# A window-attention loop with modulation, projections and gating beside it: other places for the extra work, and jobs split around the transposes

### Which function is being tuned?

```python
_modulation(cond, w, b) = split(silu(cond) @ w + b, 6)      # w is 1024 x 6144 for each of 2 layers
q = rope(h @ w_in[:, :512]);  k = rope(...);  v = ...       # 8 query heads, 2 key heads, 64 wide
s_loc = where(|qpos - kpos| <= 128, q k^T / 8, -1e30)       # blocks of 128 queries, 3 blocks of keys
s_ctx = q kc^T / 8                                          # 256 context keys
p = softmax(concat(s_loc, s_ctx, sink));  o = p @ concat(v, vc)
u, gv = gelu(h @ w_in[:, 768:1280]), gelu(h @ w_in[:, 1280:])   # spatial gating
```

### What was edited?

1. The q jobs of it 1 and 2 move to rounds 5, 9, 12, 15, 19 and 22 (from 3, 7, 11, 12, 16 and 20). Those of it 3 stay.
2. A batch of modulation is one entry of `first`: all 8 chunks in one round, 2, 7, 11, 14 and 17. SyncE issues the chunks that take the place of these 8 in the same round.
3. Gates 0 to 9 are in rounds 20 to 30, with two in rounds 22 and 25, the others in rounds 32 to 39, with two in 35 and 37. The splits of q weights are in rounds 1, 13 and 23; those of gate weights in 18, 19 and 31, where 31 has four parts.
4. In a round that has an entry in `first` (`late`), TensorE does six eighths of the job ahead of the transposes and two eighths behind them. A batch is done wholly ahead of them. VectorE does `normalise(n)` and `mod_rows` ahead of `evacuate(n - 1)`, and ScalarE `exps(n)` and `high` ahead of `evacuate(n - 1)`. In the other rounds the order is as it was.

What is computed, and the number of instructions of each kind, stay the same.

```diff
-    q_slot = {(1, 0): 3, (1, 1): 7, (1, 2): 11, (2, 0): 12, (2, 1): 16, (2, 2): 20, (3, 0): 25, (3, 1): 29, (3, 2): 31}
+    q_slot = {(1, 0): 5, (1, 1): 9, (1, 2): 12, (2, 0): 15, (2, 1): 19, (2, 2): 22, (3, 0): 25, (3, 1): 29, (3, 2): 31}
...
-    parts = ((0, 3), (3, 6), (6, KT))
-    batch_slot = {1: 0, 2: 4, 3: 8, 4: 13, 5: 17}
-    for b, n in batch_slot.items():
-        for i, (lo, hi) in enumerate(parts):
-            first[n + i] = ("mod", b, lo, hi)
-        second[n + 2] = ("turn", b)
-    gates = [22, 23, -23, 24, -25, 26, 27, 28, -29, 30] + [32, 33, 34, -34, 35, 36, 37, -37, 38, 39]
+    for b, n in ((1, 2), (2, 7), (3, 11), (4, 14), (5, 17)):
+        first[n], second[n] = ("mod", b), ("turn", b)
+    gates = [20, 21, -22, 23, 24, -25, 26, 27, 28, 30] + [32, 33, 34, 35, -35, 36, 37, -37, 38, 39]
...
-    q_splits = {1: 1, 11: 2, 21: 3}
-    gate_splits = {20: (0, 1), 21: (2, 3), 30: (4, 5), 31: (6, 7)}
+    q_splits = {1: 1, 13: 2, 23: 3}
+    gate_splits = {18: (0, 1), 19: (2, 3), 31: (4, 5, 6, 7)}
...
-    chunk_slot = lambda i: batch_slot[i // KT + 1] + i % KT // 3
+    chunk_slot = lambda i: {1: 2, 2: 7, 3: 11, 4: 14, 5: 17}[i // KT + 1]
...
             for n in range(N + 1):
-                if n:
+                late = n in first
+                if n and not late:
                     evacuate(n - 1)
                 if n < N:
                     exps(n)
                 if n in parted_at:
                     high(parted_at[n])
+                if n and late:
+                    evacuate(n - 1)
...
             for n in range(N + 1):
+                late = n in first
                 if n < N:
                     maxima(n)
+                if late and n < N:
+                    normalise(n)
+                if n in first and first[n][0] == "mod":
+                    mod_rows(first[n][1])
                 if n:
                     evacuate(n - 1)
-                if n < N:
+                if not late and n < N:
                     normalise(n)
...
+                f = first.get(n)
+                if f:
+                    beside_free(before)
+                    before = f
+                    if f[0] == "q":
+                        job(f[1], 0, KT - 2)
+                    elif f[0] == "gate":
+                        gating(f[1], 0, KT - 2)
+                    else:
+                        modulation(f[1])
                 if n:
                     turn(n - 1)
...
+                if f and f[0] == "q":
+                    job(f[1], KT - 2, KT)
+                elif f and f[0] == "gate":
+                    gating(f[1], KT - 2, KT)
                 if n:
                     products(n - 1)
```

More of the change, by code:

```diff
@@ L612, in stage_window @@
     bank_of = lambda g: k.bank[g % 4] if g < HEAD else BESIDE
-    rotated_at = {n + 1: f[1] for n, f in first.items() if f[0] == "q" and turned(f[1])}
+    rotated_at = {n + 1: g for n, (x, g) in ((n, f) for n, f in first.items() if f[0] == "q") if turned(g)}
     parted_at = {n + 1: g for n, g in rotated_at.items()}
@@ L694, in beside @@
             def beside(f):
-                kind, i = f[0], f[1]
+                kind, i = f
                 if kind == "gate":
@@ L715, in _ @@
                         chunk(i)
-                if n in first and first[n][0] == "mod" and first[n][3] == KT:
+                if n in first and first[n][0] == "mod":
                     b = first[n][1]
@@ L979, in _ @@
             for n in range(N + 1):
+                late = n in first
                 if n < N:
                     maxima(n)
+                if late and n < N:
+                    normalise(n)
+                if n in first and first[n][0] == "mod":
+                    mod_rows(first[n][1])
                 if n:
                     evacuate(n - 1)
-                if n < N:
+                if not late and n < N:
                     normalise(n)
-                if n in first and first[n][0] == "mod" and first[n][3] == KT:
-                    mod_rows(first[n][1])
                 if n in parted_at:
@@ L1053, in gating, with modulation @@
                     x.then_inc(s_gproj, 1)
-            def modulation(b, begin, end):
-                for kt in range(begin, end):
+            def modulation(b):
+                for kt in range(KT):
                     i = KT * (b - 1) + kt
```

### What does the profiler show before the change?

One profiled execution on the slowest core, in us unless ns is written; L12 is line 12 of the kernel. 1 busy time (PEld: TensorE's weight loads), 2 busy tenths in 40 slices (PEclk: granted clock), 3 DMA queues, 4 the chain that ended last, 5 costly groups with the idle time before them and its releaser, 6 DMA issues. The chain is left out here.

```text
span 3111.7 us, 40486 instructions
## 1 busy us (share of the span) xinstructions
PE 2801.6 (90%) x15572; PEld 2292.9 (74%) x15572; DVE 1369.3 (44%) x2155; ACT 879.0 (28%) x1669; POOL 517.7 (17%) x359
## 2 busy tenths in 40 slices
PE   5999993969999999999947999999697999999993
PEld 2666773758888888888836888888576888888882
DVE  3475536553333333333382555555563333333336
ACT  4243323332112121121133443434332222122211
POOL 0000002332212111121130000000032221222214
PEclk6999996989999999999968999999898999999996
DMA  6574215431101011010132111100342111111113
GB/s 218 189 299 159 69 54 183 142 116 34 47 27 54 27 40 40 27 54 27 41 125 83 35 48 36 41 28 15 122 122 75 54 54 40 40 54 54 43 51 108
DMA packets 193647, 239.42 MB, mean 77 GB/s; under 512 B 15976, under 2 KB 154816, under 8 KB 187392
## 3 DMA queue, kind: packets, MB, share of 16 engines
q1 hardware_dynamic: 193248, 237.81, 23.7%
q10 hardware_dynamic: 288, 0.10, 0.0%
HBM read 204.22 MB, written 37.88 MB: 78 GB/s over the span
## 5 line engine op out<-in xcount | busy, mean ns | idle before, releaser
L1825 DVE TENSOR_TENSOR y<-y,pair 128x1024 f32<-128x1024 f32 x288 | 351.2, 1219 | 338.4 <-PE pair L1877 338.4
L1875 PE MATMUL pair<-m_wbh,m_ath 128*128 128x512 f32 x1152 | 449.8, 390 | 4.6 <-DVE y L1825 4.5
L1877 PE MATMUL pair<-m_wbh,m_atl 128*128 128x512 f32 x1152 | 450.4, 391 | 0.0
L1876 PE MATMUL pair<-m_wbl,m_ath 128*128 128x512 f32 x1152 | 449.3, 390 | 0.0
L1853 DVE TENSOR_TENSOR m_atl<-m_sq,m_ath 128x512 fp32r<-128x512 f32 x160 | 102.3, 640 | 695.5 <-POOL m_sq L1810 695.5
L1793 ACT ACTIVATE m_rel<-pair 128x512 f32<-128x512 f32 x160 | 88.9, 556 | 1019.3 <-PE pair L1893 1019.3
L1810 POOL TENSOR_TENSOR m_sq<-m_rel 128x512 f32<-128x512 f32 x160 | 154.0, 963 | 1214.2 <-ACT m_rel L1793 1214.2
L1891 PE MATMUL pair<-hth,m0n_wah 128*128 128x512 f32 (+1 forms) x768 | 272.6, 355 | 13.4 <-POOL m0n_wal L1803 13.4
L1893 PE MATMUL pair<-hth,m0n_wal 128*128 128x512 f32 (+1 forms) x768 | 273.1, 356 | 0.0
L1892 PE MATMUL pair<-htl,m0n_wah 128*128 128x512 f32 (+1 forms) x768 | 273.0, 356 | 0.0
L1875 PEld LDWEIGHTS pair<-m_wbh,m_ath 128*128 128x128 f32 x1152 | 216.3, 188 | 52.8 <-DVE y L1825 7.5
(11 more groups left out here) (241 smaller groups left out, 5069.5 us busy)
## 6 DMA issues: line engine op xcount, KB each, us to landing
a_ring<-in_w_mod SPq DMA_DIRECT2D x40, 1024.0 KB, 8.6
m_rawa<-in_mlp_w SPq DMA_DIRECT2D x64, 512.0 KB, 4.2
m_rawb<-in_mlp_w SPq DMA_DIRECT2D x64, 512.0 KB, 4.2
x_rows<-r_res SPq DMA_DIRECT2D x28, 512.0 KB, 3.0
r_raw<-cat_cols SPq DMA_DIRECT2D x18, 512.0 KB, 5.0
m_rawa<-x_rows SPq DMA_DIRECT2D x18, 512.0 KB, 3.7
mod_w<-in_w_mod SPq DMA_DIRECT2D x8, 1024.0 KB, 12.2
r_xin<-in_x SPq DMA_DIRECT2D x16, 512.0 KB, 3.9
```

The source lines that it names most:

```text
L1825: dve.tensor_tensor(k.y[:, t, :], k.y[:, t, :], k.pair[t % 2][:, :], ALU.add).then_inc(s_y, 1)
L1875: pe.matmul(o, ath[:, m, ts], wbh[:, m, cols], start=m == 0, stop=False)
L1876: pe.matmul(o, ath[:, m, ts], wbl[:, m, cols], start=False, stop=False)
L1877: i = pe.matmul(o, atl[:, m, ts], wbh[:, m, cols], start=False, stop=m == M - 1)
```

### What were the times without the change?

| | |
|---|---|
| median of 3 runs | 3110.83 us (3108.82 to 3113.53) |
| the profiled execution | 3113.53 us, of which the span of instructions is 3111.7 us |
| PE busy in the span | 2801.6 us, 90% |
| DVE, ACT, POOL busy | 1369.3, 879.0, 517.7 us |
| DMA queue 1 | 237.81 MB, 23.7% of 16 engines' span |
| the loop of the changed stage | first scores at 122.32 us, last products at 466.84 us |

### Faster or slower?

New time over old: 1.0172, so slower.

The changed kernel takes 3165.1 us (median of 4 runs, 3158.52 to 3169.23), the kernel before 3109.98 us beside it (4 runs, 3108.82 to 3113.53). The ratio is 1.0172, 95% interval 1.0154 to 1.019: 1.7% slower, 55 us. The forecast was 3161 us, range 3130 to 3183.

The account below looks back on a forecast made before the run. TensorE, in fixed order, was taken as the bound, so stalls add to the time. The terms 31.5 + 11.5 + 3 + 1.8 - 4.4 - 3.4 + 9.9 gave +49.9 us on 3110.83: 3160.7 us, range 3130 to 3183.

Parts of the forecast that it names:

- The batches: Five modulation batches, each in one row: ring stall 4.9 us, products' wait 0.9, clock 1.5 each; net +31.5 us.
- The queue: Loads ahead of batches: quiet queue, 4.9 us stall each; only the first batch's two q loads add 1.8 us.
- The clock: Lower TensorE clock from the batches' stalls: 1.5 us a batch, bounds 0 and 3, 7.5 us in all.
- my 26.3: Ring waits in the five batches: 4.9 us each, plus 1.8 us for q loads ahead of the first.
- The emptied rounds: Rounds left with no work beside them: 9.5 us idle plus 2 us of clock, +11.5 us, 8 to 24.
- The start: Rounds 0 and 1 lose cover for the first softmax: waits of 1.5 and 0.8 us; about +3 us, 1 to 6.
- The job form: Full q jobs split around the transposes: softmax and VectorE's copies both fit, counted as 0.
- The short jobs: Rounds 12 and 22, jobs of 256 columns: matmuls ahead do not cover the softmax, 0.9 us each, +1.8 us.
- The q split: Moved from round 11 to 13, hidden by a batch: waits of 1.7 and 1.2 us and 1.5 us dip go, -4.4 us.
- Gate 0: Gate splits moved to rounds 18 and 19: TensorE waits 3.0 us at gate 0, clock 1.1 us; net -3.4 us.
- Gate 10: Four-part split in round 31: wait of 10 us, products 2.0, clock 2.3; net +9.9 us, 6 to 13.
- The rivals on the clock: Clock stays low through batches and empty rounds, 3180 us, chance 0.17; or stalls come, clock hardly falls, 3146 us, 0.18.

Follow-up runs that it names:

- experiment 3: The changed kernel with chunks 6 to 8 of each batch not loaded, their matmuls reading buffers 1 to 3 again: 3125.27 us, ratio 1.0049.
- experiment 10: The changed kernel with its tables and whole batches, but the engines' order of the kernel before: 3154.41 us, ratio 1.0145.
- experiment 7: The changed kernel with the q weights of the third and fourth group loaded one round later, behind the chunk requests: 3159.13 us, ratio 1.0166.
- experiment 5: The changed kernel with twelve extra matmuls into unused columns ahead of the wait for each of chunks 6 to 8: 3163.93 us, ratio 1.0184.

### Why the prediction held, and where it missed

- **The batches** were named as the main loss and are: 40 us by experiment 3. In the trace they last 70.0 us in all, where the prediction has 62.8 (5 x 12.2 + 1.8), and the low clock behind them costs 5.4 us more. *The queue* was too small: "five filled buffers mean a quiet queue" failed for batch 4, where I had not followed the q loads of the moved split past SP. Of the 7.2 us too few, 3.9 are this batch, and 1.4 are batch 3, whose chunk 6 landed later with no q load ahead of it. The q loads cost 2.0 us in batch 1 and 4.1 in batch 4, where I had 1.8 in all; of these, 1.4 and 1.8 us are SyncE's wait for the split, in which it issues no chunk. The other 1.7 us are slow last chunks. *The clock* was about the right size, 7.1 us against 7.5, but not batch by batch. Most of the slow chunks cost nothing, since the next chunk had not landed yet; only the last ones of batches 1 and 3 did, 0.85 us each, and the work behind these two, 0.9 and 4.5 us. Batches 2, 4 and 5 paid nothing, so the fit of 1.5 us a batch is luck. The 26.5 us of ring waits, too, only seem to match my 26.3: batches 1, 3 and 4 waited longer before chunk 6, less before 7 and 8, where slow chunks took up the time. The products' waits behind the batches, 0.80, 0.99, 0.88, 0.99 and 0.99 us, are the 0.9 foreseen.
- **The emptied rounds:** 1.46 us five times, 0.88 in 8 and 18, 1.24 in 10, together 10.3 us against 9.5. The 2 us of clock did not come.
- **The start:** waits of 1.5 and 0.9 us, as foreseen. The lower clock lasted to 132 us, to 129 before, and costs about 1 us more by the starts of the matmuls.
- **The job form:** "I count 0" failed. Where a full job covers the softmax it does hold for the waits, but the pieces cost about 0.1 us a round, the order behind a batch costs the products' wait that I had put down to the batch, and gates 0 and 10 lose cover. All of it is 11 us (experiment 10), of which my sum had 4.5 (the products) under another name.
- **The short jobs** of rounds 12 and 22: 0.3 and 0.4 us, not 0.9 each.
- **The q split:** its waits are gone, as foreseen.
- **Gate 0:** the wait is 3.10 us against 3.0. The clock behind it cost 2.6 us (18 matmuls in 6.87 us; 4.28 at the full level), not 1.1, so the move won 1.8 us, not 3.4.
- **Gate 10:** 10.5 us against 10, the products 1.6 against 2.0, and clock 1.5 against 2.3. Net 9.2 us, against 9.9.

The whole came out near the forecast partly by luck, because errors of both signs were added: the batches too light by some 5 us, gate 0 by 1.6 and the pieces of the jobs by some 2.5, the clock in the emptied rounds, the short jobs and gate 10 too dear by about 4. The difference of 4 us between forecast and median is inside the spread of the kernel's own runs, so it proves no single term; the rows above do.

The rivals on the clock both fell, but the clock did move. The granted clock was 0.88 in the 200 us from 125 to 325, where it was 0.97 before; over the whole stage, 125 to 525 us, it was 0.93, against 0.97 in the earlier trace rows. So it neither stayed low throughout nor stayed up. The Trainium skill, TensorE: Matmul & The Clock Gate, section HAM oscillation, describes groups of matmuls ahead of waits of about 3 to 5 us for a DMA, which restart at the lower level each time. Batches 1, 3 and 4 of the changed kernel agree: their first waits are 3.6, 3.1 and 5.7 us. Batches 2 and 5 have shorter waits, 1.4 to 1.9 us, and kept the full level; but in experiment 7 the clock fell in batch 3 behind waits of 1.65 and 1.46 us. The Trainium skill, DMA: Bandwidth & Descriptors, section Rules for kernel authors, advises to issue early and wait late; the ring's row, 1.9 us before and 26.5 after, shows the cost of the opposite.

**Still open.** Why the clock held in batches 2 and 5, whose waits were much like those of batch 3 in experiment 7, where it fell. Why chunk 6 of batch 3 landed 6.4 us after its request and that of batch 2 after 5.0 us, with no q load ahead of either. And whether the fill of experiment 5 gains the few us that its trace shows, since four runs do not resolve them.

### What carries over to other kernels?

A row of matmuls that needs more buffers than the ring has pays the landing of each further load in full: spread it over as many rounds as the loads need, or put other work in the middle of it. A table of slots and the order of instructions that goes with it are one change; measured apart they cost 45 and 31 us, together 55, so costs of halves can't be added. When a step is moved, follow its loads, and the wait of the engine that issues them, up to the next user of that queue.

### What was not expected of the hardware?

- Waits of 1.5 to 1.9 us three times within 7 us left the full clock alone in batch 2, while one of 3.1 us in batch 3 was followed by the lower level for some 17 us, until about 234.6 us.
- The same load of 1 MB, first of its row, landed 5.0 us after its request in batches 2 and 5, 5.5 us in batch 1 and 7.2 us in batch 4 behind two loads of q weights (512 KB in all), and 6.4 us in batch 3 with none ahead.
- TensorE took 25 us of extra matmuls in the gaps of a load stream without delaying it: the late chunks of batch 3 there started 2.6 us apart, beside 2.5 us without them (216.74, 219.24 and 221.73 us).
